# A hybrid decoder layer on eight cores: the second q unit's rotary partner, the norm weights and the first positions made on TensorE

**Trace summary.** How to read it: one execution, slowest core, us unless ns; L and a number is a source line. 1 busy time by engine, 2 the same in 40 slices (tenths; PEclk the granted TensorE clock), 3 DMA queues, 4 the chain that set the end, 5 groups by cost and what they waited for, 6 DMA issues and landing times.

```text
span 737.0 us, 16442 instructions; the slowest of 8 cores (733.5 to 737.0 us)
## 1 busy us (share of the span) xinstructions
PE 684.1 (93%) x6309; PEld 548.4 (74%) x6326; DVE 423.7 (57%) x684; ACT 276.6 (38%) x421; POOL 193.6 (26%) x197
## 2 busy tenths in 40 slices
PE   1849999999999999999999999999999999999983
PEld 0647788888888888867978778588686785877861
DVE  6548666676686766646543664355752647445463
ACT  3324634343444433336242434324434145322311
POOL 4122112130412121301141504215134042250420
PEclk9999999999999999999999999999999999999997
DMA  9999526259513142499992121131030210402123
GB/s 214 165 241 191 153 53 171 57 153 191 143 48 119 49 127 67 145 163 186 179 193 58 44 82 48 44 117 53 34 100 16 87 59 1 129 16 86 45 61 124
DMA packets 32810, 77.62 MB, mean 105 GB/s; under 512 B 4347, under 2 KB 6907, under 8 KB 32734
## 3 DMA queue, kind: packets, MB, share of 16 engines
q1 hardware_dynamic: 21758, 54.89, 24.9%
q0 software_dynamic: 10976, 21.69, 19.4%
HBM read 71.91 MB, written 17.56 MB: 121 GB/s over the span
## 4 chain that ended last, share of the span: by engine, by line
PE 80%; DVE 7%; DMA 5%; issue 4%; ACT 1%; SPq 1%; POOL 1%; DVEq 0%; POOLq 0%; ACTq 0%
PE bigA L261 27%; PE bigB L261 26%; PE bigA L271 7%; PE bigB L271 6%; PE ps L312 2%; DMA x<-x 2%; DMA ws<-w_units 2%; PE pk L324 2%; DMA r<-r 1%; PE tp L335 1%; PE ps L465 1%; PE pk L479 1%; PE ps L467 1%; PE tp L488 1%; PE tp L279 1%
## 5 line engine op out<-in xcount | busy, mean ns | idle before, releaser
L261 PE MATMUL bigA<-hR,ws 128*128 128x256 bf16 x1536 | 177.7, 275 | 6.3 <-DMA ws<-w_units 6.2
L261 PE MATMUL bigB<-hR,ws 128*128 128x256 bf16 x1536 | 177.2, 274 | 0.1
L261 PEld LDWEIGHTS bigA<-hR,ws 128*128 128x128 bf16 x1536 | 149.7, 99 | 27.0 <-issue 8.0
L261 PEld LDWEIGHTS bigB<-hR,ws 128*128 128x128 bf16 x1536 | 149.3, 98 | 20.1 <-issue 1.8
L1099 ACT ACTIVATE ra<-ps 128x1024 bf16<-128x1024 f32 x60 | 61.4, 1024 | 75.4 <-PE ps L312 75.4
L1333 POOL TENSOR_TENSOR ra<-r 128x256 bf16<-128x256 f32 x60 | 45.9, 795 | 146.3 <-DMA r<-r 146.3
L261 PE MATMUL bigA<-GR,ws 128*128 128x256 bf16 x544 | 62.2, 273 | 2.6 <-DVE lows L777 1.0
L261 PEld LDWEIGHTS bigA<-GR,ws 128*128 128x128 bf16 x544 | 52.6, 98 | 10.1 <-issue 4.0
L261 PE MATMUL bigB<-GR,ws 128*128 128x256 bf16 x480 | 54.8, 272 | 0.9 <-DVE r L804 0.6
L261 PEld LDWEIGHTS bigB<-GR,ws 128*128 128x128 bf16 x480 | 46.6, 98 | 7.0 <-issue 1.4
L727 DVE TENSOR_TENSOR ra<-ra,maskF 128x1024 bf16<-128x1024 bf16 x60 | 44.7, 745 | 10.8 <-ACT ra L1099 10.8
(11 more groups left out here) (179 smaller groups left out, 1015.7 us busy)
## 6 DMA issues: line engine op xcount, KB each, us to landing
ws<-w_units POOLq DMA_DIRECT2D x18, 1024.0 KB, 20.1
x<-x SPq DMA_DIRECT2D x27, 512.0 KB, 4.7
r<-r SPq DMA_DIRECT2D x60, 128.0 KB, 2.3
out<-x SPq DMA_DIRECT2D x15, 512.0 KB, 4.3
yscr<-ys SPq DMA_DIRECT2D x16, 256.0 KB, 2.7
hscr<-hR SPq DMA_DIRECT2D x8, 512.0 KB, 5.6
hR<-hscr SPq DMA_DIRECT2D x8, 512.0 KB, 4.4
ys<-yscr SPq DMA_DIRECT2D x16, 256.0 KB, 2.7
```

The costliest lines, as they stand in the source:

```text
L261: m = e.matmul(p[:, c * 256:(c + 1) * 256], lhsT=w[:, k, c * 128:(c + 1) * 128], rhs=src[:, k, :], start=(k == 0), stop=(k == 7))
```

**Starting point.**

| | before |
|---|---|
| time, median of 3 runs | 738.95 us (lowest 738.13) |
| the profiled execution: its time / its span | 738.92 us / 737.0 us |
| TensorE matmuls (PE) busy | 684.1 us, 93% of the span |
| VectorE (DVE) busy | 423.7 us, 57% |
| ScalarE (ACT) busy | 276.6 us, 38% |
| GpSimd (POOL) busy | 193.6 us, 26% |
| DMA moved | 77.62 MB, mean 105 GB/s |

**Reference program.**

```python
h = rms_norm(x, norm_w)                       # norm_w: one row of 1024, the same for every token
a_q, a_k, a_v, a_gate, b_q, ... = split(h @ w_in)
q, k = rope(a_q, positions), rope(a_k, positions)
o_a = sliding_window_attention(q, k, a_v, sinks) * silu(a_gate)
y_a = o_a @ w_a_proj
o_b = rms_norm(gated_linear_attention(...), b_out_norm_w) * silu(b_gate)
y_b = o_b @ w_b_proj
x = x + (sigmoid(m_a) * y_a + sigmoid(m_b) * y_b) @ w_out
return rms_norm(x, final_norm_w)

def rope(x, positions):                       # ang = positions * inv_freq
    x1, x2 = x[..., :half], x[..., half:]     # half = 32
    return concat([x1 * cos - x2 * sin, x2 * cos + x1 * sin])
```

**Patch.** The second q unit of the first group gets its partner from TensorE too: a new unit `("SW", 1)` in the order of PSUM buffers, two float32 matmuls with the permutation matrix, and an add on VectorE that writes `TQ`. SyncE's `swap_q(1)` and GpSimd's `rot_q(1)` are dropped, and later units count one set of transfers less. Of the norm weights and the first positions one row is loaded; a matmul with a row of ones as the stationary operand spreads it over the partitions in PSUM. The norm weights are then copied to SBUF by VectorE; the positions are cast as one row first, and the angles read them from PSUM.

```diff
-    o = [("Q", 0), ("KV", 0), ("Q", 1)]
+    o = [("Q", 0), ("KV", 0), ("Q", 1), ("SW", 1)]
...
+        nw_row, pos_row = R1[0:1, 1, :], R1[0:1, 2, 0:512]
...
# TensorE
+            def swap_second():
+                u = ("SW", 1)
+                e.wait_ge(s["v_rqB"], 2)
+                claim(u)
+                for j in range(2):
+                    m = e.matmul(bank(u)[:, 512 * j:512 * j + 512], lhsT=swap_f, rhs=RQB[:, 2 * j:2 * j + 2, :], start=True, stop=True)
+                m.then_inc(s["p_swap"], 1)
+
+            e.wait_ge(s["dnw"], 16)
+            for j in range(2):
+                m = e.matmul(bigs[0][:, 512 * j:512 * j + 512], lhsT=ones_f[0:1, :], rhs=nw_row[:, 512 * j:512 * j + 512],
+                             start=True, stop=True)
+            m.then_inc(s["p_nw"], 1)
+            e.wait_ge(s["v_tab"], 1)
+            e.matmul(pk4[:], lhsT=ones_f[0:1, :], rhs=pos_row, start=True, stop=True).then_inc(s["p_pos"], 1)
             hT(0)
...
                         if g > 0:
                             oT(g - 1, 3)
                             GA(2 * g)
+                        else:
+                            swap_second()
...
# VectorE, angles_a
-                e.wait_ge(s["dpos%d" % half], 16)
...
-                e.tensor_copy(out=ang, in_=pos_in[half].bitcast(I32)).then_inc(tab, 1)
-                e.wait_ge(tab, base + 1)
-                e.tensor_scalar(out=ang, in0=ang, scalar1=invf_sb, scalar2=None, op0=ALU.mult).then_inc(tab, 1)
+                    e.wait_ge(s["p_pos"], 1)
+                    src = pk4[:]
+                else:
+                    e.wait_ge(s["dpos1"], 16)
+                    e.tensor_copy(out=ang, in_=pos_in[1].bitcast(I32)).then_inc(tab, 1)
+                    e.wait_ge(tab, base + 1)
+                    src = ang
+                e.tensor_scalar(out=ang, in0=src, scalar1=invf_sb, scalar2=None, op0=ALU.mult).then_inc(tab, 1)
...
# VectorE, rope_q
-                elif q > 1:
-                    e.wait_ge(s["dsw"], 64 * (q - 1))
+                elif q == 2:
+                    e.wait_ge(s["p_swap"], 3)
+                elif q > 2:
+                    e.wait_ge(s["dsw"], 64 * (q - 2))
...
# VectorE, start
+            e.wait_ge(s["dpos0"], 16)
+            e.tensor_copy(out=pos_row, in_=pos_in[0][0:1, :].bitcast(I32)).then_inc(s["v_tab"], 1)
             var(0)
-            e.wait_ge(s["dnw"], 16)
+            e.wait_ge(s["p_nw"], 1)
+            e.tensor_copy(out=normw, in_=bigs[0][:]).then_inc(s["v_nw"], 1)
+            e.wait_ge(s["v_nw"], 1)
             h(0)
...
                     if k < 63:
                         mask(k + 1)
+                    if k == 0:
+                        e.wait_ge(s["p_swap"], 3)
+                        e.wait_ge(s["v_rqA"], 2)
+                        e.tensor_tensor(out=TQ[:, 4:8, :], in0=quad(("SW", 1)), in1=RQA, op=ALU.add).then_inc(s["g_T"], 1)
...
# GpSimd
-                e.wait_ge(s["dsw"], 64 * q)
+                e.wait_ge(s["dsw"], 64 * (q - 1))
...
             wload("ma", 0)
-            rot_q(1)
             wload("ma", 1)
             wload("wa", 0)
...
# SyncE
             x_load(0)
-            e.dma_start(out=normw, in_=norm_w).then_inc(s["dnw"], 16)
+            e.dma_start(out=nw_row, in_=norm_w[0:1, :]).then_inc(s["dnw"], 16)
+            e.dma_start(out=pos_in[0][0:1, :].bitcast(I32), in_=pos[0, 0:1, :]).then_inc(s["dpos0"], 16)
             x_load(1)
             e.dma_start(out=cst_sb[:], in_=cst).then_inc(s["dconst"], 16)
-            e.dma_start(out=pos_in[0].bitcast(I32), in_=pos[0]).then_inc(s["dpos0"], 16)
             x_load(2)
             x_load(3)
-            swap_q(1)
             e.dma_start(out=pos_in[1].bitcast(I32), in_=pos[1]).then_inc(s["dpos1"], 16)
             x_load(4)
             x_load(5)
```

More of the change, by code:

```diff
@@ L32 @@
     "dys0 dys1 dyl0 dyl1 dxb0 dxb1 dst0 dst1 "
-    "p_hT p_swap p_Q p_KV p_GA p_MA p_YA p_sc p_pv p_oT p_LOW p_GK p_QE p_KE p_V p_GB p_MB p_YB p_OUT "
+    "p_hT p_nw p_pos p_swap p_Q p_KV p_GA p_MA p_YA p_sc p_pv p_oT p_LOW p_GK p_QE p_KE p_V p_GB p_MB p_YB p_OUT "
     "p_att p_kT p_o p_inc p_ob "
-    "v_set v_tab v_var v_h v_rqB v_rqA v_rkB v_kv v_msk v_den v_rec v_on v_sga v_oT v_ya "
+    "v_set v_nw v_tab v_var v_h v_rqB v_rqA v_rkB v_kv v_msk v_den v_rec v_on v_sga v_oT v_ya "
     "v_spl v_low v_gup v_scan v_qe v_ke v_atm v_vo v_ob v_sgb v_inc v_obT v_yb v_mrg v_cadd v_vc v_fin "
@@ L90 @@
 FIRST_EXPLICIT = PLACE[("LOW", 0)]
-FREED_BY = {"Q": "v_rqA", "KV": "v_kv", "GA": "v_sga", "MA": "a_tma", "YA": "v_ya", "LOW": "v_low",
+FREED_BY = {"Q": "v_rqA", "SW": "g_T", "KV": "v_kv", "GA": "v_sga", "MA": "a_tma", "YA": "v_ya", "LOW": "v_low",
             "QE": "v_qe", "KE": "v_ke", "V": "a_V", "GB": "v_sgb", "MB": "a_tmb", "YB": "v_yb", "OUT": "v_cadd"}
```

**Outcome.** Change in run time: -0.74%.

The changed kernel took 734.02 us (median of 4 runs, 733.76 to 734.58); the kernel before, 739.08 us: 5.1 us, or 0.7%, less. The ratio is 0.9926, 95% interval 0.9913 to 0.9939; it leaves out one run of the kernel before, of 857.24 us, in which the chip was in a slower state.

A forecast was written before the change was run, and what follows sets the result against it. TensorE was taken as nearly always busy after the first 80 us, so gains lay in the first group: 5.5 (stall) + 0.5 (clock) + 0.5 (start) = 6.5 us off 738.95, predicting 732.5 us, range 728.5 to 737.

The forecast's parts named there:

- The main cause: First group, idle 6.68 us before the attention-value matmuls at 54.94 us: x-block and partner-transfer waits both go; 5.5 us credited.
- VectorE would take over as the limit: Behind the first group's stall: VectorE, already packed there, becomes the limit, so only 5.5 of 6.68 us are credited.
- the swap fits into a gap: Second q unit's partner: about 1.94 us of TensorE fits where TensorE waited anyway; VectorE's 1.23 us add joins its queue.
- the 6.0 credited for stall and clock: First group: 5.5 us for the stall ahead of the attention-value matmuls plus 0.5 us for the granted clock.
- Not stalling is worth perhaps 0.5 us: At the first group's stall, the granted clock dropped to a mean of 0.68; avoiding that gains perhaps 0.5 us.
- The start, the mis-sized term: First q matmuls, waiting 6.20 us for weights: 0.75 MB of loads go, others move in; 0.5 us credited.
- about as much as that transfer: Kernel start: the norm-weight row's broadcast and copy cost about what the full load's 1.10 us wait did; first h no earlier.
- the rival: Loads pulled forward share DMA with first weights: first q matmuls 4 us later, later weights waited for, 741.5 us; no separate chance.

**Why the prediction was right, and where its sum was not.**

The forecast was 732.5 us, 6.5 us faster; the kernel went from 739.08 to 734.02 us, 5.1 us faster.

**The main cause, as forecast.** In the first group TensorE stood idle 6.42 us (median of the eight cores) ahead of the attention-value matmuls near 56 us; with the change that idle time is 0 on every core. Two waits made it, both for the mask that these matmuls read: behind the mask stood an x block that SyncE loaded only after the four partner transfers, and a rotary multiply that waited for the transfers themselves. With the x loads moved ahead of the transfers and nothing else changed, 3.10 us of idle time stayed and the time was the same (ratio 0.9995, the first q unit coming 2.8 us later); with the swap on TensorE and the x loads left at their old time, 3.64 us stayed. The swap on TensorE takes the transfers away and so frees the loads behind them, and both waits go. It alone, with the norm weights and positions loaded in full, gave a ratio of 0.9955. That VectorE would take over as the limit held too: the next attention-value matmuls idle 1.83 us for a mask, in the kernel before 0 on the page's core. So did the forecast that the swap fits into a gap. In the kernel before, the second attention-value matmuls stood behind 3.26 us of idle time on every core:

```profile
39.77 0.40 PE L324 MATMUL pk<-ra 128*128 128x65 bf16 x8 [3.26 <-DVE ra L727]
```

In the changed kernel the same place holds 0.76 us of idle time, the swap of 1.95 us, and 0.55 us of idle time, 3.26 us together: on TensorE the swap cost nothing.

**How the sum came close.** By medians of the eight cores the changed kernel was 2.4 us ahead at the first q unit, 2.5 us behind at the third, 4.7 us ahead at the masked matmuls (51.39 against 56.09 us), and 3.5 us ahead at the last attention-value matmuls of the group. From the third q unit to the masked matmuls it won some 7 us, 6.4 of idle time and up to 0.8 of clock (that unit took 4.50 us before and 3.67 after), against the 6.0 credited for stall and clock. A start that was sized too small, and a loss that the sum did not hold, then worked against each other, as the next paragraphs show; that they did not leave the forecast further off is in part luck.

**The clock.** "Not stalling is worth perhaps 0.5 us" was too low where the stall ended: the k matmuls behind it took 1.89 us in the kernel before and 1.05 us after, on the pages' cores and on six of the eight.

```profile
55.80 1.89 PE L296 MATMUL bigB<-hR,wkv 128*128 128x256 bf16 x8
```

But part of that loss came back elsewhere, below: the mean granted clock from 25 to 90 us was 0.92 to 0.95 on the eight cores before and 0.95 to 0.97 after.

**The start, the mis-sized term.** The prediction credited 0.5 us there. Two things were off. The broadcast and its copy did not cost "about as much as that transfer" of the full norm weights: the first h started at 10.14 us instead of 7.80 (medians). That cost nothing at the first q unit, because the first q unit was waiting for weights; these came earlier, and the unit started at 18.35 us instead of 20.78 (median), 2.4 us better, since the 0.75 MB that is no longer loaded had stood beside the weights. With the swap but without the broadcasts it started at 23.68: the loads that move in cost 2.9 us there, and the bytes saved gave back 5.3. So the broadcasts paid through the DMA engines, not through the norm weights' own wait: alone, with the partner still moved by DMA, they gave a ratio of 0.9978.

**The wait that was only in the rival.** The sum held nothing for later weights; the forecast's strongest way to a slower outcome had it, as "weights of later units become the wait", with the first unit late. The first unit was early and the second one waited: it idled 3.27 us (median) for weights that it did not wait for on any core before, and then ran 5.32 us instead of 3.65, at a granted clock of 0.50 from 34.6 to 38.0 us of the page's core. By the third q unit the kernel was 2.5 us behind the kernel before (43.56 against 41.03 us). The cause is that the loads freed by the change, the second positions and two x blocks, go out at 12 to 23 us beside those weights; the kernel before sent them from 39.7 us on. With these loads held until the weights had landed, and all else the same, the weights were issued at the same time (12.47 against 12.41 us), the wait was 0 on seven cores and 0.79 us on one, and the kernel took 0.9880 of the time before (0.9863 to 0.9897), against 0.9926 (0.9913 to 0.9939). So the change gave back about 0.46% of 739 us, 3.4 us, of what it could have gained (at the last attention-value matmuls of the group, 68.65 against 72.45 us, it is 3.8). With the loads held, the clock from 25 to 90 us was 1.00 on seven cores. That the weights are issued later, behind the late h (0.6 us in the median), is not the cause: with the broadcasts alone, and the partner still moved by DMA, h is as late (10.54 us), and the second unit waits on one core of eight.

The Trainium skill, "DMA: Bandwidth & Descriptors", section "Queues, rings and completion order", says that each DMA engine takes turns, packet by packet, between the queues that have work for it. The traces agree as far as they go: loads on SyncE's queue that are issued later let weights on GpSimd's queue land earlier, by 31.24 us instead of 34.26, and while both were under way in the changed kernel the DMA share of the core stood at 1.06 (the number before the last):

```profile
18.90:31.00 12.10, 10.72 (x70) 7.63 (x70) 7.66 (x12) 4.80 (x7) 1.30 (x2) 1.00 1.06 215
```

How the DMA engines chose between the two queues is not in the traces.

What stays open: of the 5.1 us, 3.5 us stand at the last attention-value matmuls of the first group (75.96 against 72.45 us). At the attention-value matmuls after them it is 4.0 us (80.78 against 76.82): three of the eight cores of the kernel before ran the matmul unit between the two in 4.76 to 5.33 us, with stretches at a granted clock of 0.50, and all cores of the changed kernel in 3.67. The rest appears later, in small pieces that were not traced one by one. With the broadcasts alone, nothing at all stands at that first point (76.03 us) and the run still ended 0.22% faster.

**What to carry to other kernels.**

When one wait is taken away, look for a second one that ended just before it: here either of the two, left alone, kept about half of the stall. When a queue stops waiting, ask what it now issues early and beside which transfers; here the DMA engines were full, and a load that nobody needed for 20 us was better held until the weights ahead of it had landed (a ratio of 0.9880 instead of 0.9926). Bytes saved in such a stretch paid at the transfer that TensorE waited for, not at their own.

**What was not expected of the hardware.**

The broadcast of one row of 1024 float32 values to 128 partitions, two matmuls with a single row of contraction, took 3.75 us of TensorE (5.06 us on), while the swap with 128 rows over as many columns took 1.95 us (41.48 us on). The first q unit likewise took 6.31 us, where an undisturbed unit of 32 such matmuls takes 3.65 us. The granted clock in the windows of both stretches (4 to 9 us and 19 to 22 us) is given as 1.00. The matmuls' own rate contradicts that (same core; stretch, length, busy us of TensorE and its matmuls, granted clock, DMA share, GB/s):

```profile
19.90:23.90 4.00, 4.00 (x21) 1.00 1.04 199
23.90:24.90 1.00, 1.00 (x9) 1.00 1.09 244
34.70:37.70 3.00, 3.00 (x16) 0.50 1.07 152
```

All of these matmuls have 256 columns. The first q unit ran 21 of them in 4 us with 1.00 given, 5.3 a us; the second ran 16 in 3 us at 0.50, also 5.3 a us. The rate rises inside the first unit, to 9 in the us from 23.90 on, and the first change of the clock that this core's trace holds is at 24.38 us, to 1.00. So the first unit ran at the low level until then, and the 1.00 given for the first 24 us is not a reading. That the broadcast ran at the low level too fits its 3.75 us against 1.95, nearly twice, but is not shown by itself: one row and 128 rows were not timed at one clock.
